# A hybrid decoder layer on eight cores: bf16 copies of the weights, waits inside instructions, and the convolution's root out of the mixed row

## The chip, the cores and the metric

One Trainium2 chip, all eight cores, each with its own sequence of the batch; the cores exchange nothing. The metric is the device time in microseconds of the slowest core. Engines: TensorE (PE; its weight loads are PEld in the profile), VectorE (DVE), ScalarE (ACT), GpSimd (POOL), SyncE (SP). The profile is of the slowest core.

## The reference

Per core a sequence of 4096 tokens with 1024 channels passes three sub-layers, each with a norm before it and a norm on its output, which is added to the residual:

```python
u = rmsnorm(h, norm_mix_pre); proj = u @ w_in
y_conv = short_conv_mixer(bg, cg, xin, conv_w)      # bg * causal conv of width 3 over cg * xin
y_att = nsa_mixer(...)   # 8 heads of 64: compressed + selected + window branch, gated
mixed = jnp.concatenate([rmsnorm(y_conv, norm_conv_out), rmsnorm(y_att, norm_attn_out)], axis=-1)
h = h + rmsnorm(mixed @ w_out, norm_mix_post)
...
h = h + rmsnorm(ox @ w_o_x, norm_x_post)            # cross attention, 4 heads of 256, 256 memory tokens
...
h = h + rmsnorm((jax.nn.silu(g) * up) @ w_down, norm_ffn_post)     # width 2816
```

The compressed branch scores 32-token blocks at a stride of 16; the sum of its probabilities over a group of four heads picks 16 blocks of 64 keys per query, on which the selected branch ("slc") attends. The window branch sees 512 keys.

## The kernel before, in words

**Tiling and order.** The sequence runs in 8 chunks of 512 tokens (tt: its four tiles of 128). `merged` (L235) writes one list of stages for all engines: each stage has a weight, attention of chunk c fills the stretch from c to c + 1, and the cross attention and the feed-forward part of chunk c are spread over the attention of chunk c + 1. Every engine then walks this same list and emits its part of each stage, so the list is each engine's program order. Chunk 7's cross attention and feed-forward stand alone at the end, chunk 0's attention (nearly) alone at the start.

**Attention of one chunk** (`attention_stages`, L110): transposes of u, eight projections with three rotations, the compression MLP ("hid"), values and gates ("vg"), twelve convolution products ("cproj"), the convolution's norm ("csum"), then the branches cmp, win and slc, each over 8 heads. `branch` (L94) emits score, then three tiles later the value product. A score (L582) goes to one of two PSUM banks (ring SC), ScalarE takes the exponential (L855) into one of four P buffers, GpSimd masks it where it must (L996 to L1004), and TensorE multiplies with the values (L601) into one of two banks (ring O). At a head's end VectorE reads the bank: clamp of the denominator (L1312), reciprocal (L1314), gate weight (L1316), and sums into YATT (L1322 to L1332) and into IMP, the importances. A "pick" (L1345 to L1361) finds the top 16 blocks for one token tile and one group of heads; four of each group are put between heads, group 0's in cmp (heads 4 to 7), group 1's in win (heads 0 to 3). A "bias" (L611, L862) transposes the result into the queries.

**The convolution's norm.** TensorE sums the squares of Y with a matrix of ones, which leaves the sum in all 128 partitions (L557); ScalarE takes the root (L845); VectorE the reciprocal (L1286) and the product of Y, gain and 1/root into MTC (L1291), four times. The first head of cmp waits on VectorE until all four are made.

**Norms.** ScalarE squares and sums (L746), GpSimd makes the mean (L969) and its power -1/2 (L971), VectorE scales.

**Weights.** All come from HBM in float32 and are cast to bf16 by GpSimd's DMA queue (L965): tiles of 128x2048, 512 KB as bf16, in two rings: A (3 buffers, 15 tiles per chunk, attention) and B (5 buffers, 46 tiles per chunk, the rest; 8 more for the memory at the start). Every chunk loads them all anew: 120 + 368 + 8 loads. A load is issued at the end of the stage that used its buffer last, in GpSimd's program order among masks and row sums. SyncE's queue moves x, the residual, stores, gains, and the rotated keys and queries (L1080, eight DMAs for each of three rotations).

**Waits.** Nearly each one is an instruction of its own (`wait_ge`) in front of the one that needs it, on all engines. `pe_bank` waits for the last reader of a PSUM bank, `pe_value` for each P tile.

Of the kernel before, what the change touches and what calls it, by code (L numbers as in the profile page):

```python
# [109 lines left out]
def attention_stages(c, n):  # L110
# [36 lines left out]
    between = [(1, (1.0, ("bias", c, 0)))] + [(i, (0.6, ("pick", c, 1, i))) for i in range(4)] + [(6, (1.0, ("bias", c, 1)))]  # L147
# [161 lines left out]
def lay_out(S, known):  # L309
# [17 lines left out]
    cols_d = din("cols", [128, 4])  # L327
    out_d = nc.dram_tensor("out", [S, D], F32, kind="ExternalOutput").ap()
# [11 lines left out]
    for use, n in slot_end.items():  # L340
        slot_ends.setdefault(n, []).append(use)

    es = ExitStack()
    with es:
# [17 lines left out]
        ident = sb("ident_s", [128, 128], BF16); ones = sb("ones", [128, 128], BF16)  # L362
# [24 lines left out]
        SUMS = sb("SUMS", [128, 48], F32); RS = sb("RS", [128, 48], F32); POWER = sb("POWER", [128, 1], F32)  # L387
# [4 lines left out]
        imp2 = sb("imp2", [128, 64], F32); wrk = sb("wrk", [128, 64], F32)  # L392
        mx = sb("mx", [128, 16], F32); nbq = [sb("nbq%d" % i, [128, 128], BF16) for i in range(4)]
        thr = sb("thr", [128, 1], F32)
# [10 lines left out]
        with st_v:  # L405
            ZCB = sb("ZCB", [128, 2, 514], F32, st_v); ZC = [ZCB[:, i, :] for i in range(2)]; Y = sb("Y", [128, 4, CH], F32, st_v)
            YSQ = sb("YSQ", [128, 4, CH], BF16, st_v); XIN = sb("XIN", [128, CH], F32, st_v)
            TAP = sb("TAP", [128, CH], F32, st_v); RB = XIN
        st_a = ExitStack()
        with st_a:  # L410
            YATT = sb("YATT", [128, 4, 512], F32, st_a); IMP = sb("IMP", [128, 2, 4, 64], F32, st_a)
            part = sb("part", [128, 4, 64], F32, st_a)
# [34 lines left out]

        def pe_weights(*stage):
# [10 lines left out]
        def pe_bank(r, *use):  # L459
            ps, before = r.take(*use)  # L460
            if before:
                pe.wait_ge(*ev.at("bank_read", *before))
            return ps

        def pe_turn(kind, c, tt):
            t = (kind, c, tt)
            r = front(tt) if kind in ("a", "ya") else B
            pt = pe_bank(r, "turn", *t)[:, :].bitcast(BF16)
# [6 lines left out]
            for k in range(4 if kind == "ya" else 8):  # L475
                ins = pe.transpose(pt[:, k * 128:(k + 1) * 128], ub[:, k * 128:(k + 1) * 128], ident[:])  # L476
            ins.then_inc(*ev.up("pe_turn", "turned", *t))

        def pe_hb(kv, hc):
# [4 lines left out]
            ps = pe_bank(SC, "hb", kv, hc)  # L484
            for m in range(16):
                ins = pe.matmul(ps[:, 0:1], w3[:, m, :], PES[:, kv * 16 + m:kv * 16 + m + 1], start=(m == 0), stop=(m == 15))
            ins.then_inc(*ev.up("pe_mm", "mm", "hb", kv, hc))
            pe_used("hb", kv, hc)

        def pe_proj(c, blk):  # L490
            slot, half = PROJ_SLOT[blk]
            pe_weights("proj", c, blk)
            pe.wait_ge(*ev.at("bank_read", "turn", "a", c, 3))
            w3 = v3(w_of(slot, c), 8, 256)
            ps = pe_bank(front(half), "proj", c, blk)
            for k in range(8):
                ins = pe.matmul(ps[:, :], w3[:, k, half * 128:(half + 1) * 128], UT[:, k, :], start=(k == 0), stop=(k == 7))  # L497
# [1063 lines left out]
```

## Time and profile before

| | |
|---|---|
| median of three runs | 3181.15 us (3177.8 to 3321.52) |
| the profiled execution | 3175.0 us, span 3174.0 us |
| the cores' spans in it | 3144.8 to 3174.0 us |
| TensorE / VectorE / ScalarE / GpSimd busy | 85% / 49% / 46% / 24% |
| mean granted clock of TensorE, core 6 | 0.898 |

Read the busy shares first, then the chain of work that ended last, then TensorE's waits, and only then single stretches of a chunk: chunks differ, because what is merged into them does.

### The profile page before, as it was taken

Reading aid. Unit: us, or ns where it says so; the run is one execution under the profiler, and the core shown is the slowest. Engines: PE = TensorE matmul, PEld = TensorE weight load, DVE = VectorE, ACT = ScalarE, POOL = GpSimd, SP = SyncE. Lnnn points to the kernel's source line nnn. Section 1 sums busy time; section 2 is a strip of 40 time slices with the busy share of each in tenths; the row PEclk is TensorE's granted clock in tenths of the full one; section 3 lists DMA queues with packets and bytes.
Section 4 is the critical chain, followed back from the end, with each engine's and each line's share of the span. In section 5 each row is a group of like instructions: output and inputs, shape, how many; then the busy total and the mean of one; then the engine's idle time right before and its main releaser. Section 6 shows DMA issues by size and latency. Waiting matters only on the chain.

```text
span 3174.0 us, 63968 instructions; the slowest of 8 cores (3144.8 to 3174.0 us)
## 1 busy us (share of the span) xinstructions
PE 2696.1 (85%) x17504; PEld 1364.5 (43%) x17504; DVE 1546.0 (49%) x3589; ACT 1464.7 (46%) x3029; POOL 768.4 (24%) x1857
## 2 busy tenths in 40 slices
PE   3676898988898888988899888998889988889687
PEld 1343344534453354534544355443554435544233
DVE  4455555455645446454465434554246552242443
ACT  1242364146512573247822587225882248841321
POOL 2132142133212312133221322123112131122121
PEclk8767779968998899998999899997999989999889
DMA  7636426935396437944297532974318652169477
GB/s 157 129 56 121 74 49 131 165 59 121 77 181 106 101 61 148 172 79 116 48 179 133 115 61 48 181 126 109 61 35 155 118 103 63 17 108 159 112 122 131
DMA packets 105001, 340.23 MB, mean 107 GB/s; under 512 B 15712, under 2 KB 24416, under 8 KB 104544
## 3 DMA queue, kind: packets, MB, share of 16 engines
q0 software_dynamic: 73600, 261.51, 48.8%
q1 hardware_dynamic: 31072, 74.63, 7.3%
q8 instruction: 170, 2.79, 0.3%
q14 instruction: 159, 1.30, 0.1%
HBM read 572.40 MB, written 16.78 MB: 186 GB/s over the span
## 4 chain that ended last, share of the span: by engine, by line
PE 67%; DVE 9%; issue 8%; ACT 7%; DMA 5%; POOL 3%; DVEq 1%; ACTq 0%; POOLq 0%; SPq 0%
PE psb L637 27%; PE pss L582 11%; PE psb L690 9%; PE pso L601 5%; ACT P L855 4%; DMA WA<-wa 4%; PE pss L549 2%; PE pso L549 2%; PE pss L497 2%; PE pso L497 2%; ACT junk L746 2%; PE psb L476 1%; DVE TH L1377 1%; POOL RS L971 1%; POOL P L1000 1%
## 5 line engine op out<-in xcount | busy, mean ns | idle before, releaser
L855 ACT ACTIVATE P<-pss 128x512 bf16<-128x512 f32 (+1 forms) x1728 | 873.8, 530 | 486.7 <-PE pss L582 434.3
L637 PE MATMUL psb<-UTBF,WB 128*128 128x512 bf16 x3328 | 821.2, 388 | 37.6 <-DVE AT L1410 26.0
L582 PE MATMUL pss<-QS,KE 128*128 128x512 bf16 (+3 forms) x1152 | 431.0, 376 | 93.0 <-ACT P L855 87.7
L637 PEld LDWEIGHTS psb<-UTBF,WB 128*128 128x128 bf16 x3328 | 315.2, 100 | 378.9 <-issue 74.6
L690 PE MATMUL psb<-WB,AT 128*128 128x512 bf16 x1408 | 384.1, 410 | 2.8 <-DVE UTBF L1417 2.5
L965 POOL DMA_DIRECT2D WB<-wb x368 | 208.9, 569 | 657.4 <-PE psb L637 493.9
L601 PEld LDWEIGHTS pso<-VV,P 128*128 128x128 bf16 x4224 | 272.2, 99 | 179.9 <-issue 37.4
L601 PE MATMUL pso<-VV,P 128*128 128x65 bf16 x4224 | 322.2, 196 | 10.8 <-POOL P L1000 9.5
L896 ACT ACTIVATE TH<-psb 128x512 f32<-128x512 f32 x176 | 104.7, 595 | 362.2 <-PE psb L637 361.7
L1000 POOL TENSOR_SCALAR_AFFINE_SELECT P<-P 128x128 bf16<-128x128 bf16 x512 | 164.4, 329 | 433.7 <-ACT P L855 427.3
L1377 DVE SCALAR_TENSOR_TENSOR TH<-psb,RS,gpost_s 128x512 f32<-128x512 f32 x160 | 119.6, 747 | 281.4 <-POOL RS L971 263.6
L1405 DVE SCALAR_TENSOR_TENSOR TH<-TH,psb 128x512 f32<-128x512 f32 x176 | 120.6, 685 | 224.3 <-ACT TH L896 224.1
L582 PE MATMUL pss<-QS,KW 64*128 64x128 bf16 (+1 forms) x480 | 167.9, 354 | 36.2 <-ACT P L855 25.3
L582 PEld LDWEIGHTS pss<-QS,KE 128*128 128x128 bf16 x1152 | 113.9, 99 | 195.0 <-issue 141.0
L690 PEld LDWEIGHTS psb<-WB,AT 128*128 128x128 bf16 x1408 | 128.1, 102 | 150.0 <-issue 45.3
L746 ACT ACTIVATE junk<-psb 128x512 bf16<-128x512 f32 x192 | 114.4, 596 | 137.3 <-PE psb L690 71.2
L965 POOL DMA_DIRECT2D WA<-wa x120 | 65.6, 547 | 428.8 <-PE pso L549 122.5
L1410 DVE SCALAR_TENSOR_TENSOR AT<-psb,TH 128x512 bf16<-128x512 f32 x176 | 121.3, 689 | 94.2 <-PE psb L637 90.7
L601 PE MATMUL pso<-VW,P 128*128 128x65 bf16 x1200 | 131.1, 214 | 37.1 <-POOL P L1000 27.7
L637 PE MATMUL psb<-WB,UTBF 128*128 128x512 bf16 x512 | 150.0, 391 | 3.6 <-DVE TH L1377 1.8
L1380 DVE TENSOR_TENSOR H<-H,TH 128x512 f32<-128x512 f32 x192 | 133.2, 694 | 20.3 <-DVE TH L1377 0.5
L971 POOL TENSOR_TENSOR RS<-SUMS,POWER 128x1 f32<-128x1 f32 x226 | 132.4, 586 | 34.8 <-POOL SUMS L969 1.3
(189 smaller groups left out, 3334.8 us busy)
## 6 DMA issues: line engine op xcount, KB each, us to landing
WB<-wb POOLq DMA_DIRECT2D x368, 512.0 KB, 6.3
WA<-wa POOLq DMA_DIRECT2D x120, 512.0 KB, 7.3
XT<-x SPq DMA_DIRECT2D x32, 512.0 KB, 7.3
H<-x SPq DMA_DIRECT2D x32, 512.0 KB, 5.0
out<-H SPq DMA_DIRECT2D x32, 512.0 KB, 2.9
gpost_s<-gpost SPq DMA_DIRECT2D x24, 512.0 KB, 8.6
WB<-wm POOLq DMA_DIRECT2D x8, 512.0 KB, 11.9
QS<-RO SPq DMA_DIRECT2D x128, 32.0 KB, 7.2
```

The lines of the kernel that those rows point to most:

```text
L497: ins = pe.matmul(ps[:, :], w3[:, k, half * 128:(half + 1) * 128], UT[:, k, :], start=(k == 0), stop=(k == 7))
L582: pe.matmul(ps[:, qs], lhsT, rhs, start=True, stop=True).then_inc(*ev.up("pe_score", "s", br, c, h, j))
L601: ins = pe.matmul(po[:, tt * n:(tt + 1) * n], pt[:, tt * 128:(tt + 1) * 128], v, start=(first and tt == lo), stop=(end and tt == hi - 1), ...
L637: ins = pe.matmul(ps[:, :], lhsT_of(k), rhs_of(k), start=(k == 0), stop=(k == 7), skip_group_check=True)
L690: ins = pe.matmul(ps[:, :], AT[:, 4 * u + k, tt * 128:(tt + 1) * 128], w3[:, k, :], start=(u == 0 and k == 0), stop=(u == 5 and k == nk - ...
L746: act.activation(out=junk[:, 0:n], in_=src, func=AF.Square, accum_out=SUMS[:, col:col + 1]).then_inc(*ev.up("act_square", "sumsq", *t))
L855: act.activation(out=pt[:, qs], in_=SC.of("s", br, c, h, j)[:, qs], func=AF.Exp, scale=0.125).then_inc(*ev.up("act_exp", "bank_read", "s", ...
L965: pool.dma_start(out=buf[:, :], in_=w_d[array][row]).then_inc(*ev.up("w%s_slot%d" % (name, n % len(W[name].bufs)), "w", *use, by=16))
L971: pool.tensor_tensor(RS[:, col:col + 1], SUMS[:, col:col + 1], POWER[:, :], ALU.pow).then_inc(*ev.up("pool_root", "rstd", *t))
L1000: ins = pool.affine_select(out=pt[:, d:d + 128], in_=pt[:, d:d + 128], pattern=[[1, 128]], compare_op=ALU.is_ge, fill=zero, base=0, channe ...
L1377: ins = dve.scalar_tensor_tensor(out=post[:, :], in0=src_of(hf), scalar=RS[:, col:col + 1], in1=gpost[:, hs], op0=ALU.mult, op1=ALU.mult)
L1380: dve.tensor_tensor(H[:, tt, hs], H[:, tt, hs], post[:, :], ALU.add).then_inc(*ev.up("dve_res", "res", i, c, tt, hf))
```

## The change

1. **Kept weights.** A second copy of the weights in HBM, in bf16. The first load of each tile is cast as before (of ring A those of chunks 0 and 1); after it SyncE stores the buffer to the copy (`sp_keep`; of ring A in chunk 1, of ring B in chunk 0), and all later loads (`pool_reload`) read the copy, still from GpSimd's queue. A load that overwrites a buffer whose tile is being stored waits for that store.
2. **Waits.** Where an instruction waits for one thing last, the wait stands in the instruction (`_wait_ge`) rather than before it, on TensorE for the first matmul of a group. Waits that an earlier one covers are dropped: P buffers on ScalarE, P tiles of unmasked values, repeated ones of stages.
3. **The convolution's root.** MTC holds Y times gain, unscaled, made in the convolution stage. The sum of squares becomes a column per token tile; GpSimd makes from it 1/(mean + eps) and the scaled eps for the attention half's norm and for the output norm, which undoes the missing scale of the row (`pool_csum`, `pool_unit`, `pool_pair`).
4. **Smaller edits.** The gates' (1 + tanh)/2 is made once by GpSimd; win and slc need no clamp instruction; a pick's multiply, add and memset are done for four tiles at once, its reduce and one of two outputs go; group 1's picks stand one head later, and so does its bias.

```diff
-    between = [(1, (1.0, ("bias", c, 0)))] + [(i, (0.6, ("pick", c, 1, i))) for i in range(4)] + [(6, (1.0, ("bias", c, 1)))]
+    between = [(1, (1.0, ("bias", c, 0)))] + [(1 + i, (0.6, ("pick", c, 1, i))) for i in range(4)] + [(7, (1.0, ("bias", c, 1)))]
...
+        def free_bank(ins, event):
+
+            if event:
+                ins._wait_ge(*ev.at(*event))
...
         def pe_csum(c):
-            ps = pe_bank(SC, "ysum", c)
+            ps, free = bank(SC, "ysum", c)
             pe.wait_ge(*ev.at("ysq", c, 3))
-            for ct in range(4):
-                ins = pe.matmul(ps[:, :], ones[:], YSQ[:, ct, :], start=(ct == 0), stop=(ct == 3))
+            for tt in range(4):
+                for ct in range(4):
+                    ins = pe.matmul(ps[:, tt:tt + 1], YSQ[:, ct, tt * 128:(tt + 1) * 128], ones[:, 0:1], start=(ct == 0), stop=(ct == 3),
+                                    skip_group_check=True)
...
-            pe.matmul(ps[:, qs], lhsT, rhs, start=True, stop=True).then_inc(*ev.up("pe_score", "s", br, c, h, j))
+            ins = pe.matmul(ps[:, qs], lhsT, rhs, start=True, stop=True).then_inc(*ev.up("pe_score", "s", br, c, h, j))
+            free_bank(ins, free)
...
-            pe.wait_ge(*ev.at("p", br, c, h, j))
...
+                if tt == lo and (masked(br, c, j) or tile in tiles(br, c)[-2:]):
+                    ins._wait_ge(*ev.at("p", br, c, h, j))
...
         def act_csum(c):
             act.wait_ge(*ev.at("mm", "ysum", c))
-            act.activation(out=RB[:, :], in_=SC.of("ysum", c)[:, :], func=AF.Sqrt, bias=EPSC, scale=1.0 / 512).then_inc(
-                *ev.up("act_root", "bank_read", "ysum", c))
+            if c > 0:
+                act.wait_ge(*ev.at("conv_mean", c - 1))
+            act.activation(out=SUMS[:, 44:48], in_=SC.of("ysum", c)[:, 0:4], func=AF.Copy).then_inc(*ev.up("act_ysum", "bank_read", "ysum", c))
...
-            pt, before = P.take(br, c, h, j)
-            if before:
-                act.wait_ge(*ev.at("pv", *before))
...
+        def pool_reload(name, n):
+
+            if n >= len(slot_order[name]) or cast_use(name, slot_order[name][n]):
+                return
+            use = slot_order[name][n]
+            buf, before = slot_of[use]
+            pool.wait_ge(*ev.at("w_used", *before))
+            if first_use(name, before):
+                pool.wait_ge(*ev.at("kept", *slot_source(name, before)))
+            array, row = slot_source(name, use)
+            pool.wait_ge(*ev.at("kept", array, row))
+            pool.dma_start(out=buf[:, :], in_=kept_d[array][row]).then_inc(*ev.up("kept_w%s_slot%d" % (name, n % len(W[name].bufs)), "w", *use, by=16))
...
+            pool.tensor_scalar(CONV[:, 0:4], SUMS[:, 44:48], 1.0 / 512, EPS, ALU.mult, ALU.add).then_inc(*ev.up("pool_conv", "conv_mean", c))
+            pool.tensor_tensor(CONV[:, 4:8], CONV[:, 0:4], POWER[:, 1:5], ALU.pow)._wait_ge(*ev.at("conv_mean", c)).then_inc(*ev.up("pool_conv", "conv_inv", c))
+            pool.tensor_scalar(CONV[:, 8:12], CONV[:, 0:4], EPS, None, ALU.mult).then_inc(*ev.up("pool_conv", "conv_eps", c))
+            pool.tensor_scalar(CONV[:, 12:16], CONV[:, 4:8], 1.0 / 512, None, ALU.mult)._wait_ge(*ev.at("conv_inv", c)).then_inc(*ev.up("pool_conv", "conv_factor", c))
+            pool.tensor_scalar(CONV[:, 16:20], CONV[:, 4:8], EPS, None, ALU.mult).then_inc(*ev.up("pool_conv", "conv_scaled", c))
...
+        def sp_keep(use):
+
+            name = "A" if use in slot_order["A"] else "B"
+            array, row = slot_source(name, use)
+            if array != "wm" and first_use(name, use):
+                sp.wait_ge(*ev.at("w", *use))
+                slot = slot_order[name].index(use) % len(W[name].bufs)
+                sp.dma_start(out=kept_d[array][row], in_=slot_of[use][0][:, :]).then_inc(*ev.up("keep%s_slot%d" % (name, slot), "kept", array, row, by=16))
...
-            for stage, *a in order:
+            for n, (stage, *a) in enumerate(order):
+                for use in slot_begin.get(n, ()):
+                    sp_keep(use)
...
+                dve.tensor_scalar(MTC[c % 2][:, ct, :], Y[:, ct, :], gcols[:, 32 + ct:33 + ct], None, ALU.mult)._wait_ge(*ev.at("bank_read", "conv", c, ct, 2)).then_inc(*ev.up("dve_conv", "mixed", c, ct))
-
-        def dve_csum(c):
-            dve.wait_ge(*ev.at("bank_read", "ysum", c))
-            dve.reciprocal(RB[:, :], RB[:, :]).then_inc(*ev.up("dve_rstd", "conv_rstd", c))
...
-            dve.tensor_reduce(thr[:, :], mx[:, 8:16], AX.X, ALU.min).then_inc(*ev.up("dve_pick", "pick", *t, 6))
```

## Rows read from the trace of the kernel before

**Rows 1.** The page's head and its busy time by engine
```profile
span 3174.0 us, 63968 instructions; the slowest of 8 cores (3144.8 to 3174.0 us)
...
PE 2696.1 (85%) x17504; PEld 1364.5 (43%) x17504; DVE 1546.0 (49%) x3589; ACT 1464.7 (46%) x3029; POOL 768.4 (24%) x1857
```

**Rows 2.** The cores: span and mean granted TensorE clock
```profile
core 6: 3174.0 us, clock 0.898
```

**Rows 3.** The page's chain that ended last, by engine
```profile
PE 67%; DVE 9%; issue 8%; ACT 7%; DMA 5%; POOL 3%; DVEq 1%; ACTq 0%; POOLq 0%; SPq 0%
```

**Rows 4.** Waits of TensorE: total us, times, longest us
```profile
PE pss L582 <- ACT P L855: 124.8, 249, 2.6
...
PE pso L510 <- DMA WA<-wa: 8.1, 5, 3.0
```

**Rows 5.** Stretches from each convolution's end: length, busy us by engine, clock, DMA share, GB/s
```profile
127.00:185.00 58.00, 37.10 (x186) 17.32 (x184) 41.12 (x154) 23.29 (x44) 16.44 (x37) 0.59 0.26 46
...
629.00:687.00 58.00, 46.99 (x184) 17.08 (x183) 34.87 (x118) 19.62 (x40) 13.96 (x33) 0.59 0.37 62
...
1342.00:1400.00 58.00, 51.00 (x276) 20.83 (x275) 36.76 (x128) 26.62 (x51) 15.32 (x36) 0.91 0.49 86
...
sum 464.00, PE 379.55 PEld 152.03 DVE 297.46 ACT 188.49 POOL 120.65; mean PE 47.44 PEld 19.00 DVE 37.18 ACT 23.56 POOL 15.08
```

**Rows 6.** Timeline of chunk 2 behind the convolution: start us, us, engine, line, operation
```profile
634.65 1.28 ACT L845 ACT_TABLE_LOAD   x1 [1.25 <-PE pss L557]
...
636.65 1.28 ACT L855 ACT_TABLE_LOAD   x1
636.73 3.35 DVE L1286 RECIPROCAL XIN<-XIN 128x512 f32<-128x512 f32 x1 [4.06 <-ACT XIN L845]
...
637.94 1.08 ACT L855 ACTIVATE P<-pss 128x512 bf16<-128x512 f32 x2
...
640.26 3.38 DVE L1291 SCALAR_TENSOR_TENSOR MTC<-Y,gcols_s,XIN 128x512 bf16<-128x512 f32 x4 [0.17 <-DVE XIN L1286]
...
643.74 0.16 DVE L1312 TENSOR_SCALAR den<-pso 128x4 f32<-128x4 f32 x1
```

**Rows 7.** Groups of VectorE by line: busy us, mean ns, idle before
```profile
L1328 DVE TENSOR_TENSOR IMP<-IMP,part 128x252 f32<-128x252 f32 x48 | 20.8, 433 | 5.0
...
L1273 DVE TENSOR_SCALAR TAP<-ZCB,cw_s 128x512 f32<-128x512 f32 x32 | 15.5, 485 | 0.0
```

**Rows 8.** Groups of GpSimd by line
```profile
L971 POOL TENSOR_TENSOR RS<-SUMS,POWER 128x1 f32<-128x1 f32 x226 | 132.4, 586 | 34.8 <-POOL SUMS L969 1.3 <-ACT P L855 0.5 <-ACT junk L746 0.4
...
L969 POOL TENSOR_SCALAR SUMS<-SUMS 128x1 f32<-128x1 f32 x226 | 51.1, 226 | 262.7 <-ACT junk L746 242.6 <-POOL SUMS L980 15.8
```

**Rows 9.** A group of TensorE's weight loads
```profile
L582 PEld LDWEIGHTS pss<-QS,KE 128*128 128x128 bf16 x1152 | 113.9, 99 | 195.0 <-issue 141.0
```

**Rows 10.** Timeline of chunk 2: the first and the last operation of a pick
```profile
656.06 0.22 DVE L1345 TENSOR_TENSOR imp<-IMP,pat_s 128x63 f32<-128x63 f32 x1
...
658.39 0.25 DVE L1361 TENSOR_SCALAR nbq<-imp,thr 128x64 bf16<-128x64 f32 x1
```

**Rows 11.** The page's DMA queues: packets, MB, share of 16 engines
```profile
q0 software_dynamic: 73600, 261.51, 48.8%
q1 hardware_dynamic: 31072, 74.63, 7.3%
```

**Rows 12.** Timeline of chunk 1's compression stage: loads, rotated queries, the late matmul
```profile
283.41 1.17 POOL L965 DMA_DIRECT2D WA<-wa  x2
...
291.94 5.00 SPq L1080 DMA_DIRECT2D QS<-RO  x8
...
302.88 2.04 PE L510 MATMUL pss<-KC,WA 128*128 128x64 bf16 x16 [15.26 <-DMA WA<-wa]
```

**Rows 13.** The chain around 1427 us, a handoff to TensorE: start us, us, what
```profile
1426.58 0.50 ACT P L855
1427.08 0.14 issue
```

More of the change, by code:

```diff
@@ L341, in lay_out @@
         slot_ends.setdefault(n, []).append(use)
+    slot_begin = {}
+    for n, stage in enumerate(order):
+        for ring_name, use in slots_of(stage):
+            if use not in [u for us in slot_begin.values() for u in us]:
+                slot_begin.setdefault(n, []).append(use)
+    first_uses = {}
+    for ring_name in ("A", "B"):
+        for use in slot_order[ring_name]:
+            source = slot_source(ring_name, use)
+            if source[0] == "wa" and use[1] == 0:
+                continue
+            first_uses.setdefault(source, use)
     es = ExitStack()
@@ L503, in pe_hid @@
             w3 = v3(w_of("w1", c, kv, hc), 16, 128)
-            ps = pe_bank(front(hc), "hid", c, kv, hc)
+            ps, free = bank(front(hc), "hid", c, kv, hc)
             if hc == 0:
@@ L526, in pe_ck @@
         def pe_ck(c):
-            ps = pe_bank(SC, "ck", c)
+            ps, free = bank(SC, "ck", c)
             pe.wait_ge(*ev.at("hidden", c, 0, 1))
@@ L564, in pe_score @@
             qs = slice(lo * 128, hi * 128)
-            ps = pe_bank(SC, "s", br, c, h, j)
+            ps, free = bank(SC, "s", br, c, h, j)
             if first:
@@ L587, in pe_value @@
             if first:
-                pe_bank(O, "o", br, c, h)
+                _, free = bank(O, "o", br, c, h)
+                if free:
+                    pe.wait_ge(*ev.at(*free))
                 if br == "cmp":
@@ L633, in pe_group @@
         def pe_group(use, stage, part, lhsT_of, rhs_of):
-            ps = pe_bank(B, *use) if part == 0 else B.bufs[B.place[use]]
+            ps, free = bank(B, *use) if part == 0 else (B.bufs[B.place[use]], None)
             for k in (2 * part, 2 * part + 1):
                 ins = pe.matmul(ps[:, :], lhsT_of(k), rhs_of(k), start=(k == 0), stop=(k == 7), skip_group_check=True)
+                if k == 0:
+                    free_bank(ins, free)
             if part == 3:
@@ L685, in pe_down @@
             nk = 4 if u < 5 else 2
-            ps = pe_bank(B, "down", c, hf, tt) if u == 0 else B.bufs[B.place["down", c, hf, tt]]
-            pe.wait_ge(*ev.at("at", c, 4 * u + nk - 1))
+            ps, free = bank(B, "down", c, hf, tt) if u == 0 else (B.bufs[B.place["down", c, hf, tt]], None)
+            if hf == 0 and tt == 0:
+                pe.wait_ge(*ev.at("at", c, 4 * u + nk - 1))
             w3 = v3(w_of("down", c, hf, u), 4, 512)
@@ L1025, in gpsimd_program @@
                     pool_score(*a)
+                elif stage == "vg" and a[1] == 3:
+                    pool.tensor_scalar(GT[:, :, :], GT[:, :, :], 0.5, 0.5, ALU.mult, ALU.add)._wait_ge(*ev.at("vv", a[0], 3)).then_inc(*ev.up("pool_gates", "gates", a[0]))
+                elif stage == "csum":
+                    pool_csum(*a)
                 elif stage == "out" and a[3:] == [1, 3]:
```

325 lines of the change are left out of this document (171 added, 154 removed).

## The prediction

> **What bounds the kernel now.** I read the head of the page and the cores first. The profiled execution spans 3174.0 us on core 6 (3175.0 us as timed), TensorE is busy 85% of it and the next engine, VectorE, 49% [rows 1]. So TensorE bounds the kernel, but with two losses: 478 us without a matmul (3174.0 - 2696.1), and a mean granted clock of 0.898 [rows 2]. The clock has two levels, 1.2 and 2.4 GHz, so (1 - 0.898) x 2 x 3174 = 647 us were spent at the lower one. Then the chain that ended last [rows 3]: 67% of it is TensorE, 9% VectorE, 7% ScalarE, 5% DMA, and 8% (about 254 us) is "issue", time between a release and the start of the released instruction. Last, the waits of TensorE [rows 4]: scores wait for an exponential to read their bank, 249 times and 124.8 us; weights of ring A that come late show as 8.1 us in five waits there, and one long one of 15.26 us [rows 12]. The DMA queues are therefore not the bound, though the weights take half of them [rows 11].
>
> The stretches table [rows 5] cuts out the 58 us that begin where each chunk's convolution ends. In the eight together TensorE idles 464 - 379.6 = 84.4 us; 20.9 us of it in chunk 0 (clock 0.59) and 11.0 us in chunk 2 (0.59), but 7.0 us in chunk 4 (0.91). In the early chunks VectorE sets the pace there (41.1 us busy in chunk 0 with a gap behind each dependent step); later TensorE has feed-forward matmuls to fill in.
>
> **The change, part by part.**
>
> *Root out of the mixed row.* In chunk 2 [rows 6] ScalarE loads a table at 634.65, takes the root, loads the table back at 636.65, and its first exponential runs at 637.94. VectorE does a reciprocal of 3.35 us and four products of 3.38 us in all, and only then reads the first compressed head, at 643.74. The new row is scaled by the post norm, so the root becomes a per-token column: root, its table load, reciprocal and four products go (the load back stays, since the sine's table is in before it). The four products come back as a tensor_scalar from Y, 485 ns each by the like row [rows 7], inside the convolution stage where a matmul group of another engine covers them (1.9 us a chunk; without cover it would be 15.5 us in all). GpSimd gets five operations on four columns a chunk. The nearest rows are its 226 ns and 586 ns ones [rows 8]: about 1.5 us, ahead of the first mask, beside the first exponential. TensorE's sum is 16 one-column products with 16 weight loads of about 99 ns [rows 9] for four wide ones: about +0.6 us a chunk, +5 us. What is won on the path: the exponential starts 1.7 us earlier (0.7 of root and 1.28 of table less a copy of 0.2) and VectorE is free when head 0's value is there. That is 4 us in chunk 2, about 6 us each in chunks 0 and 1 (little else fills TensorE there), 2 us in chunk 3, 1 us in each of chunks 4 to 7: 22 us, net of the sum 17 us. Bounds: 7 us (12 of chunks 0 and 1 less 5) to 49 us (8 x 6.7, the reciprocal and the products whole, less 5).
>
> *Picks.* One pick of a token tile runs from 656.06 to 658.64, 2.6 us [rows 10]. After the change the multiply, the add and the memset are done once for four tiles (about 430 ns each by the 128x252 row [rows 7]), the reduce and the second tensor_scalar are gone. Four picks fall from 10.3 us to about 2.3 + 3 x 1.3 = 6.2 us: 4 us a group, 8 us a chunk, 64 us of VectorE. On the path it counts where VectorE leads: 8 us each in chunks 0 and 1, 5 in chunk 2, 4 in chunk 3, 2 in each later one: 33 us. Bounds 16 and 64 us. The clamp of the denominator goes in two branches: 128 x (0.16 + about 0.1 of gap) [rows 6], on the path in chunks 0 and 1 alone: 6 us. Moving the second group's picks and bias one head later costs nothing so long as slc starts after them; the bias has window heads 0 to 6 ahead of it now, 0 to 7 then.
>
> *Weights kept.* 496 tiles are loaded. Queue 0 takes 48.8% of the span for them, so 1549 / 496 = 3.1 us of all sixteen engines for one cast tile; queue 1, which casts nothing, needs 7.3% for 74.63 MB, so 1.6 us for a tile's 0.52 MB [rows 11]. After: 84 casts (15 + 15 of ring A, 46 of B, 8 of memory) x 3.1 + 412 reloads x 1.6 + 61 stores x 1.6 = 1020 us, for 1549 us. From chunk 2 on that takes away most of TensorE's weight waits: I take 12 us, the 8.1 us of that row and half as much for ring B, which has no such row [rows 4]. Chunk 1 pays: there [rows 12] loads issued at 283.41 landed only for the matmuls of 302.88, 15.26 us of idle, all still casts; now a load also waits until the tile before it has been stored, and SyncE comes to that store only behind eight DMAs of the rotated queries (5.0 us at 291.94). GpSimd stands at that wait, with the row sums of the output norm and the masks queued behind it. I take 10 us lost there (0 to 40: three such waits of SyncE's 5 us each with landing and a colder clock). Sum: 2 us won, -30 to +20. GpSimd still issues 496 loads, so its issue time stays.
>
> *Waits folded into instructions.* Per attention tile, 1728 of them, one wait each of the score and the exponential is folded, one of the exponential is dropped, and the value's is folded or dropped: some 6900 fewer instructions, and more elsewhere. Where TensorE streams, this is worth nothing: its sequencer runs ahead. Where it stalls, the handoff from the exponential's end to the next matmul is 0.14 us [rows 13]. Nothing here shows a folded wait. From below: 0. From above: the whole 8% issue, 254 us. Nearer is the share that a separate wait can have in a handoff: about a third of 0.14 us, 0.05 us, on the roughly 500 stalls of TensorE (25 us) and as much again for VectorE's and ScalarE's dependent steps on the chain (about 400, 20 us). I take 45 us.
>
> On VectorE the Trainium skill ("VectorE: DVE Perf Modes", section "Rules for kernel authors") speaks against this part: it advises to minimise the number of operations and not of semaphores. By that rule VectorE's share of the 20 us would be near nothing, and the sum some 15 us smaller; no run here yet separates the two.
>
> *The clock.* The idle taken away is about 17 + 33 + 6 + 2 + 45 = 103 us of 478. If 100 of the 647 us at the lower clock go with it, the matmuls in them run in half the time; 67% of the chain is theirs: 100 x 0.5 x 0.67 = 33, say 30 us. Bounds 0 and 80.
>
> **Sum.** 17 + 33 + 6 + 2 + 45 + 30 = 133 us off 3175 is 3042 us. The median of the runs shown is 3181.15, 6 us above the profiled one, so I predict 3048 us, 4.2% less.
>
> **Rivals.**
> - *Hidden after all* (20%): TensorE streams matmuls in its busy 2696 us whatever the others do. Late chunks give nothing, folded waits nothing, and only chunks 0 and 1 shorten (6 + 8 + 3 us each, 34 us). Time 3147 us. For it: in chunk 4's stretch TensorE idles just 7 us of 58. Against it: the idle and the low clock of chunks 0 to 3 are large and follow VectorE.
> - *More than I take* (10%): handoffs shorten everywhere (100 us) and the clock comes back in the early chunks (70 us). Time 2960 us.
> - *The stores bind* (5%): in chunks 0 and 1 each reuse of a slot waits for a store that SyncE issues late, 2 us on each of the 61 stores, 120 us in all; with the rest of the sum left, 3168 us. For it: the 15.26 us wait [rows 12]. Against it: ring B has five slots and its tiles are used slowly there.
> - *Weight loads come out from under the matmuls* (6%, the other side): a wait inside the first instruction of a group could keep its weight load from being run ahead. A load is 99 ns [rows 9]. On 1728 scores and as many first matmuls of values and weight groups, that is up to 340 us; from 1340 exposed loads (133 us) on the gain is gone, and all 3456 would give 3048 + 342 = 3390 us; with two thirds of them, 3276 us. Against it: in the trace now, satisfied waits stand between groups and loads run ahead all the same.
>
> A second rule of the Trainium skill bears on the new tensor_scalar ("SBUF — State Buffer", section "SBUF: two separate sides"): while VectorE runs a fast-mode SBUF-to-SBUF operation, GpSimd cannot write the descriptors of its own DMAs. By it each of the 32 new operations could hold a load by its own 0.49 us, 16 us at most if all met one; queue slots cover this, and no row here shows such a hold.
>
> **Chances and range.** My forecast has 59% (3000 to 3110), more 10%, hidden 20%, stores 5%, weight loads 6%. The two ends left out are below 2960 (5%) and above 3155 (the stores, the weight loads and a tail of hidden, 14%): range 2960 to 3155. About 2% (64 us, so 3117 us) is what a measurement of this kernel can tell from no change. Faster: 59 + 10 + a little of hidden = 70%; within: 24%; slower than 3245: 6%.
>
> **What would show it.** Right: no reciprocal of 128x512, and two table loads a chunk instead of three; VectorE's first compressed head within 5 us of the sum; queue 0 at about 29% and queue 1 at about 10%; TensorE idle near 370 us; clock near 0.91; handoff from exponential to matmul near 0.09 us. Wrong: weight loads of TensorE starting only after the matmul before has ended; waits on ring A in chunk 1 above 30 us; handoffs still 0.14 us. The prediction is wrong as a whole if idle falls and busy time rises by as much, as then the matmuls bound and not the chain.

## The result and the profile after

| | before | after |
|---|---|---|
| undisturbed executions | 3176.2 to 3181.15 us | 3016.68 and 3017.05 us |
| ratio | | 0.9492, 95% interval 0.9464 to 0.9519 |
| profiled execution, its span | 3175.0, 3174.0 us | 3017.05, 3016.0 us |

The change makes the kernel 5.1% faster, about 161 us. In four of the six executions of the new kernel one die (cores 0 to 3 or 4 to 7) ran at a granted clock of 0.77 to 0.85; times and ratios here leave such executions out, and where few are left the slowest core of each undisturbed die, of all executions, stands beside them. The same kernel, measured again on another occasion beside three variants, gave 0.9512 (0.9489 to 0.9536), undisturbed times 3015.99 to 3029.58 us. On the 17 undisturbed dies of both occasions its slowest core took 3004.9 to 3028.5 us, 3015.8 on average.

The page of the new kernel: head, busy time, DMA queues, chain by engine. It answers to [rows 1, 3, 11].

```profile
span 3016.0 us, 50888 instructions; the slowest of 8 cores (2990.6 to 3016.0 us)
...
PE 2587.6 (86%) x17285; PEld 1324.8 (44%) x17600; DVE 1454.4 (48%) x3185; ACT 1446.2 (48%) x3020; POOL 789.6 (26%) x1906
...
q0 software_dynamic: 73600, 261.51, 31.1%
q1 hardware_dynamic: 39856, 106.62, 10.2%
...
PE 66%; ACT 12%; DVE 7%; issue 6%; DMA 5%; POOL 3%; SPq 1%; DVEq 0%; POOLq 0%; ACTq 0%; another core or an unknown queue 0%
```

Queue 0 holds the engines for 31.1% of the span and no longer 48.8%, queue 1 for 10.2%. "Issue" on the chain falls from 8% to 6%. This trace lacks 315 of the 17,600 matmul records, so its idle time of TensorE reads too high. The repeat of the same kernel has them all, and stands at 12,765 instructions fewer than before:

```profile
span 3015.0 us, 51203 instructions; the slowest of 8 cores (2995.2 to 3015.0 us)
...
PE 2613.1 (87%) x17600; PEld 1323.1 (44%) x17600; DVE 1453.3 (48%) x3185; ACT 1446.2 (48%) x3020; POOL 788.9 (26%) x1906
```

Idle is 3015.0 - 2613.1 = 402 us where it was 478. Busy fell by 83 us, although the new kernel has 96 matmuls more (12 in each of the eight sums of squares; before there are 17,504). So about half of the gain is idle time and half is shorter busy time. The granted clock rose from 0.898 [rows 2] to 0.918, that is from 647 to (1 - 0.918) x 2 x 3016 = 495 us at the lower level. With TensorE busy 86% of them, the 152 us fewer would give back 152 x 0.86 / 2 = 65 us; this is an estimate, and it accounts for most of the 83.

Waits of TensorE in the new kernel (total us, times, longest), answering to [rows 4]:

```profile
PE pss L627 <- ACT P L919: 87.4, 153, 2.8
...
PE pss L541 <- DMA WA<-wa: 17.1, 1, 17.1
...
PE pso L541 <- DMA WA<-wa: 16.2, 2, 8.9
...
PE pso L541 <- DMA WA<-kept_a: 5.6, 1, 5.6
```

Scores wait for an exponential 153 times for 87.4 us, where it was 249 times for 124.8. Ring A's weights, late by 15.26 us at one place in chunk 1 before [rows 12], are now late by 33 in three waits (17.1 and 16.2). The chain around 1396 us (start, us, what) shows the handoff of [rows 13] again, now at 0.05 us:

```profile
1395.98 0.49 ACT P L919
1396.52 0.39 PE pss L627
```

From 1395.98 + 0.49 to 1396.52 is 0.05 us. That is no single case: over all scores that waited for an exponential, the median from its end to the score's start is 0.135 us before (263 of them) and 0.047 us in the new kernel (160).

Behind chunk 2's convolution [rows 6] the timeline (start, us, engine, line, operation) is now:

```profile
622.79 0.51 PEld L599 LDWEIGHTS pss<-ones,YSQ 128*128 128x128 bf16 x16 [0.28 <-DVE MTC L1379]
622.85 0.54 PE L599 MATMUL pss<-ones,YSQ 128*128 128x1 bf16 x16
...
623.54 0.17 ACT L912 ACTIVATE SUMS<-pss 128x4 f32<-128x4 f32 x1 [0.86 <-PE pss L599]
623.73 1.28 ACT L919 ACT_TABLE_LOAD   x1
...
624.22 1.04 POOL L1057 TENSOR_TENSOR CONV<-CONV,POWER 128x4 f32<-128x4 f32 x1
...
625.03 1.67 ACT L919 ACTIVATE P<-pss 128x512 bf16<-128x512 f32 x3
...
626.86 2.31 POOL L1089 TENSOR_SCALAR_AFFINE_SELECT P<-P 128x512 bf16<-128x512 bf16 x4
...
627.54 0.40 PE L649 MATMUL pso<-VCMP,P 128*128 128x128 bf16 x4 [0.62 <-POOL P L1089]
...
628.26 0.16 DVE L1402 TENSOR_SCALAR den<-pso 128x4 f32<-128x4 f32 x1 [5.72 <-PE pso L649]
```

The sum's 16 one-column products take 0.54 us in all, one table load is left of two, there is no wide reciprocal, and VectorE comes to the first head 5.4 us after the sum's start; before, the same operation stood at 643.74, 10.2 us after the sum started at 633.54. Over the eight chunks it is 4.9 to 8.0 us where it was 10.2 to 14.5. GpSimd's five new operations do cost something here: they run from 623.94 to 626.17, a DMA issue follows, and the first mask starts only at 626.86, 1.2 us after the first exponential has ended; TensorE's first value product waits 0.62 us for it (1.7 us in chunk 1).

Over the eight stretches of [rows 5], cut at the new ends of the convolution:

```profile
618.00:676.00 58.00, 47.96 (x292) 21.42 (x294) 32.92 (x115) 26.82 (x58) 22.41 (x59) 0.91 0.46 128
...
sum 464.00, PE 405.24 PEld 179.21 DVE 255.40 ACT 216.54 POOL 160.92; mean PE 50.65 PEld 22.40 DVE 31.93 ACT 27.07 POOL 20.12
```

TensorE idles 58.8 us there for 84.4 before, VectorE is busy 42 us less, and in chunk 2 the clock is 0.91 for 0.59. That is only 26 us of idle time gained. Where the rest lies shows in when each chunk's sum of squares starts (first matmul of the norm's sum in each trace; "end" is the span):

```
chunk        0      1      2      3       4       5       6       7      end
before     131.8  360.5  633.5  984.6  1346.0  1715.9  2107.4  2513.5  3174.0
after      128.6  357.4  622.8  944.6  1290.3  1640.9  2004.5  2386.3  3016.0
no copies  125.6  334.8  592.5  920.1  1274.6  1627.4  2000.5  2386.7  3019.6
no folds   135.6  369.6  640.9  979.6  1338.7  1701.0  2079.5  2481.3  3129.7
```

By chunk 2's sum the new kernel is only 10.7 us ahead; the other 147 us come after it, 16 to 31 us per chunk. The last two rows are experiments, read below.

### The profile page after: what moved, and what is told of

It is laid out like the page before. It is cut to its first block, busy times and chain, and to the rows that moved or that the text cites. A ratio compares the mean times of both kernels' runs of the same rounds, so it can differ in the third digit from the quotient of the medians.

```text
span 3016.0 us, 50888 instructions; the slowest of 8 cores (2990.6 to 3016.0 us)
## 1 busy us (share of the span) xinstructions
PE 2587.6 (86%) x17285; PEld 1324.8 (44%) x17600; DVE 1454.4 (48%) x3185; ACT 1446.2 (48%) x3020; POOL 789.6 (26%) x1906
## 3 DMA queue, kind: packets, MB, share of 16 engines
q0 software_dynamic: 73600, 261.51, 31.1%
q1 hardware_dynamic: 39856, 106.62, 10.2%
## 4 chain that ended last, share of the span: by engine, by line
PE 66%; ACT 12%; DVE 7%; issue 6%; DMA 5%; POOL 3%; SPq 1%; DVEq 0%; POOLq 0%; ACTq 0%; another core or an unknown queue 0%
PE psb L695 27%; PE psb L760 10%; PE pss L627 9%; ACT P L919 7%; PE pso L649 5%; ACT junk L818 3%; PE pss L588 3%; PE pso L588 3%; DMA WA<-wa 2%; PE pss L526 2%; PE pso L526 2%; DVE TH L1463 1%; PE psb L500 1%; POOL RS L1047 1%; POOL P L1093 1%
## 5 line engine op out<-in xcount | busy, mean ns | idle before, releaser
L695 PE MATMUL psb<-UTBF,WB 128*128 128x512 bf16 x3238 | 798.9, 385 | 30.8 <-DVE AT L1492 16.3
L627 PE MATMUL pss<-QS,KE 128*128 128x512 bf16 (+3 forms) x1063 | 395.7, 376 | 77.2 <-ACT P L919 63.6
L760 PE MATMUL psb<-WB,AT 128*128 128x512 bf16 x1354 | 352.9, 392 | 5.2 <-issue 2.7
L1042 POOL DMA_DIRECT2D WB<-kept_b x322 | 182.1, 566 | 601.2 <-PE psb L695 462.4
L1405 DVE RECIPROCAL den<-pso 128x4 f32<-128x4 f32 x128 | 22.9, 179 | 270.0 <-PE pso L649 269.6
```

Source lines behind the costliest of these rows:

```text
L627: ins = pe.matmul(ps[:, qs], lhsT, rhs, start=True, stop=True).then_inc(*ev.up("pe_score", "s", br, c, h, j))
L695: ins = pe.matmul(ps[:, :], lhsT_of(k), rhs_of(k), start=(k == 0), stop=(k == 7), skip_group_check=True)
L760: ins = pe.matmul(ps[:, :], AT[:, 4 * u + k, tt * 128:(tt + 1) * 128], w3[:, k, :], start=(u == 0 and k == 0), stop=(u == 5 and k == nk - ...
L1042: pool.dma_start(out=buf[:, :], in_=kept_d[array][row]).then_inc(*ev.up("kept_w%s_slot%d" % (name, n % len(W[name].bufs)), "w", *use, by=16))
```

## The experiments

Seven runs undo one part of the change in the new kernel: all folds, the folds of one engine (three runs), the copies, the root, the picks. Four others vary when tiles are stored or which, and one is the new kernel once more. Ratios are to the kernel before; 0.001 is 3.2 us.

**All folded waits separate again** (`no_fold`; 7938 more instructions; waits that the change dropped stay dropped). Everywhere:

```diff
-            act.activation(...func=AF.Exp, scale=0.125)._wait_ge(*ev.at("s", br, c, h, j)).then_inc(...)
+            act.wait_ge(*ev.at("s", br, c, h, j))
+            act.activation(...func=AF.Exp, scale=0.125).then_inc(...)
```

> The changed kernel with each folded wait put back as an instruction in front of its own (all four engines); waits that were dropped stay dropped. The changed kernel stands at a ratio of 0.949 to the one before, 161 us. The prediction's theory: folding was taken at 45 us and some of the clock's 30 us hangs on it, so this kernel comes to about 3017 + 55 = 3072 us (0.967), with the handoff from an exponential to the next score back at 0.14 us. Rival, from the trace of after, where the late chunks gained 16 to 31 us each and the handoff fell from 0.14 to 0.05 us: folding carries most of the gain, and this kernel is at 3110 us or more (0.979). Second rival, the Trainium skill's advice to minimise operations and not semaphores (VectorE: DVE Perf Modes): no change at all, 3017 us.

Measured: 0.9853 (0.9828 to 0.9878), span 3129.7 us, so this part is worth 0.9853 - 0.9492 = 0.036, some 115 us (108 against the repeat's 0.9512; the slowest cores of ten undisturbed dies stand 114 us above those of the new kernel). Its page and its waits:

```profile
PE 2635.8 (84%) x17285; PEld 1350.2 (43%) x17600; DVE 1452.7 (46%) x3185; ACT 1449.8 (46%) x3020; POOL 789.5 (25%) x1906
...
PE 66%; issue 9%; ACT 9%; DVE 8%; DMA 4%; POOL 3%; DVEq 0%; SPq 0%; ACTq 0%; POOLq 0%
```

```profile
PE pss L629 <- ACT P L929: 119.1, 232, 2.9
```

"Issue" is 9%, where it was 8% before the change, and scores wait 232 times. With as many matmul records as the first trace after (17,285), TensorE is idle 494 us against 428 and busy 48 us longer: of the 114 us between the spans 65 are idle time and 48 longer busy time, at a clock of 0.903 against 0.918. A dependent pair on VectorE, the denominator and its reciprocal, shows the price of one separate wait; no_fold first, then the new kernel:

```profile
648.68 0.16 DVE L1439 TENSOR_SCALAR den<-pso 128x4 f32<-128x4 f32 x1
648.95 0.18 DVE L1441 RECIPROCAL den<-den 128x4 f32<-128x4 f32 x1
649.24 0.17 DVE L1445 SCALAR_TENSOR_TENSOR wgt<-den,GT 128x4 f32<-128x4 f32 x1
```

```profile
637.14 0.15 DVE L1402 TENSOR_SCALAR den<-pso 128x4 f32<-128x4 f32 x1
637.32 0.18 DVE L1403 RECIPROCAL den<-den 128x4 f32<-128x4 f32 x1
637.53 0.17 DVE L1406 SCALAR_TENSOR_TENSOR wgt<-den,GT 128x4 f32<-128x4 f32 x1
```

Starts 0.27 and 0.29 us apart against 0.18 and 0.21: 0.08 to 0.09 us per step. The Trainium skill ("VectorE: DVE Perf Modes", section "Rules for kernel authors") says to minimise operations, not semaphores; for a wait that is an instruction of its own, these rows and the next run do not bear that out.

**One engine's folds undone** (`nofold_pe`, `nofold_dve`, `nofold_act`). The edit is the one above for that engine alone; on TensorE it is

```diff
-            return ps, (("bank_read", *before) if before else None)
+            if before:
+                pe.wait_ge(*ev.at("bank_read", *before))
+            return ps, None
```

and the same for the wait of a value's first matmul on P.

> Only TensorE's folded waits are separate instructions again (bank free ahead of a score, exponential done ahead of a value). Undoing all folds gave 0.985 of before, about 113 us over the new kernel. If the gain sits where TensorE stalls (0.09 us on each of some 500 stalls, with the clock it brings back), this run alone gives about 45 to 60 us: near 3070 us, and the handoff from exponential to score is 0.14 us again. If the gain is in VectorE's and ScalarE's dependent steps, it stays within 20 us of 3017.

> Only VectorE's folded waits are separate again. By the prediction's split (20 of 45 us for VectorE and ScalarE, times the 113 / 45 by which the whole was too small) it gives some 25 to 40 us: near 3050 us, with dependent steps 0.27 us apart where the new kernel has 0.20. By the rule that semaphores on VectorE cost nothing: within 10 us of 3017.

> Only ScalarE's folded waits are separate again, the one of each exponential on its score among them (1728). If the exponential's own start is on the chain (score, exponential, score of the bank behind it), each stall costs about 0.05 to 0.09 us more: 25 to 50 us, near 3055 us. If ScalarE has slack between exponentials: within 10 us of 3017. The three runs together should give about 113 us; clearly more or less would mean that the waits cover each other.

Measured: TensorE 0.958 (0.9553 to 0.9608), +28 us over 0.9492; VectorE one undisturbed time, 3048.36 us, +31; ScalarE 0.9619 (0.9557 to 0.9682), +40, with undisturbed times of 3055.54 and 3070.68. The slowest cores of the undisturbed dies, seven in each run, say much the same with less scatter: TensorE +33 us (3042 to 3062 us), VectorE +30 (3042 to 3050), ScalarE +36 (3042 to 3070). Together about 100 of the 115 us; what is left is GpSimd's folds, which were not undone alone, or the error of the three. In the chain of nofold_pe the handoff from exponential to score is 0.14 us again:

```profile
1426.33 0.61 ACT P L921
1426.94 0.14 issue
1427.07 0.27 PE pss L629
```

while the chain of nofold_act has 0.05 us at that place:

```profile
1447.42 0.50 ACT P L927
1447.91 0.05 issue
1447.96 0.61 PE pss L627
```

The same over all stalls of a trace, as the median time in us from the end of what was waited for to the start of what waited (nofold_dve by core 4, of its undisturbed die):

```
                        before  new    nofold_pe  nofold_dve  nofold_act  no_fold
score on exponential    0.135   0.047  0.135      0.046       0.046       0.136
exponential on score    0.082   0.023  0.022      0.023       0.082       0.082
VectorE on TensorE      0.094   0.024  0.024      0.094       0.025       0.094
```

So a handoff's price lies with the engine that receives it: 0.09 us on TensorE, 0.06 on ScalarE, 0.07 on VectorE; each run raises its own row and no other, and every engine of the loop score, exponential, value, VectorE's sum receives some. No engine's share is near nothing. The expectation that TensorE has most of it missed (28 to 33 us for 45 to 60); VectorE and ScalarE came out within what was expected of them (25 to 40 and 25 to 50).

**All weights cast again, no copies** (`no_keep`; `cast_use` always true, `sp_keep` and its waits gone).

> The changed kernel with all 496 weight tiles cast from float32 in each chunk and no copy stored or read; all else as changed. The prediction's theory: the copies are worth 2 us (12 us of weight waits gone from chunk 2 on, 10 us lost in chunk 1), so 3019 us (0.950). Rival A: stores cost more than they give (waits of 33 us in chunk 1 for 16 us before, and a chain through kept_b stores of 22 us at 507 to 557 us), so without them the kernel is faster, about 2990 us (0.941). Rival B: with the rest faster, the dense stages now ask for weights faster than casts come (97% of DMA time was taken there already), so without the copies it is 3050 us or more (0.960). Chunk starts in the trace tell the two apart: the start of chunk 2's cmp stage (622.85 us in the changed kernel) against the length of the later chunks.

Measured: undisturbed 3014.72 and 3020.63 us, the same as with copies; no interval. The slowest cores of six undisturbed dies average 3008.1 us (2998.0 to 3019.6), 8 us below those of the new kernel: the copies gain nothing, and may cost some 8 us. Queue 0 is at 52.1% of its span. But this small net hides two terms of about 30 us. In the table above it is 30.3 us ahead of the new kernel by chunk 2's sum, and loses all of that by chunk 7's. The loss of the new kernel is in chunk 1's compression stage; its timeline (stores by SyncE L1189, moves of rotated queries L1180, casts L1029):

```profile
274.33 4.99 SPq L1180 DMA_DIRECT2D QS<-RO  x8
279.41 20.13 SPq L1189 DMA_DIRECT2D kept_a<-WA  x4
280.12 0.63 POOL L1029 DMA_DIRECT2D WA<-wa  x1 [13.52 <-DMA kept_a<-WA]
289.91 2.04 PE L541 MATMUL pss<-KC,WA 128*128 128x64 bf16 x16 [17.14 <-DMA WA<-wa]
292.03 0.53 POOL L1029 DMA_DIRECT2D WA<-wa  x1 [11.28 <-DMA kept_a<-WA]
```

GpSimd stands 13.52 us at a store that SyncE issues only after eight moves; the cast leaves 10 us before the matmul that wants it. Between the sums of chunks 0 and 1 TensorE waits 34.0 us for ring A, without copies 17.9 (17.2 before the change): these 16 us are most of the 20 that the kernel without copies wins there. The gain comes late, and not on this core alone: from chunk 5's sum to chunk 6's the eight cores of the kernel without copies take 369 to 373 us, those of the new one 362 to 366. After 600 us the kernel without copies has 15.1 us of TensorE's waits on weights, the longest of them

```profile
PE psb L695 <- DMA WB<-wb: 6.4, 1, 6.4
```

and the new one has none; and its matmuls from chunk 2's sum on are busy 2176 us, those of the repeat 2156 us, with equal counts and a clock 0.01 to 0.02 higher in five of the six stretches between the sums and the end.

**SyncE's place in the queue** (`early_keep`), beside the repeat (`again`). A store is taken one ring slot earlier in SyncE's order, at the stage (`keep_at`) at which the use one before it in its ring begins:

```diff
-                for use in slot_begin.get(n, ()):
+                for use in keep_at.get(n, ()):
                     sp_keep(use)
```

> The new kernel, unchanged, beside the three below on the same chip: about 0.949 of before, near 3017 us.

> SyncE comes to each store one ring slot earlier in its order, so it is less often behind the eight moves of the rotated queries. If the 22 to 30 us that the kept weights lose in chunks 0 to 2 come from SyncE's place in the queue, as the prediction has it, the sum of chunk 2 starts some 10 to 20 us earlier than at 622.9 and the end is near 3000 us. If they come from the bytes of the stores, or if SyncE now waits earlier for a tile's landing and holds the moves behind it, nothing changes or it gets worse (3010 to 3040 us).

Measured: again 0.9512 (0.9489 to 0.9536), early_keep 0.947 (0.9442 to 0.9499). Its waits on ring A in the same stretch are

```profile
PE pss L548 <- DMA WA<-wa: 15.2, 1, 15.2
PE pso L548 <- DMA WA<-wa: 7.6, 2, 7.4
PE pss L560 <- DMA WA<-wa: 3.3, 1, 3.3
```

26 us for 34. Chunk 2's sum starts at 611.4 us (622.8 and, in the repeat, 617.8), and the span is 3007.6 us against 3015.0. The direction is that of the mechanism, the size at the low end of what was expected; the two intervals overlap, and six undisturbed dies average 7 us below those of the new kernel, so a gain of some 7 us is likely and not shown. In its timeline four stores still stand in a row for 20 us and GpSimd still waits 10.71 us at one: what is left may be the landing of the store and then of the load, as ring A has only three buffers; no run shows that.

**Stores a chunk or two later** (`late_21`: A's in chunk 2, B's in chunk 1; `late_22`: both in chunk 2).

```diff
-            if source[0] == "wa" and use[1] == 0:
+            if source[0] == "wa" and use[1] < 2 or source[0] == "wb" and use[2 if use[0] == "out" else 1] < 1:
                 continue
...
-            return first_use(name, use) or slot_source(name, use)[0] == "wa" and use[1] == 0
...
+            return first_use(name, use) or array == "wa" and chunk < 2 or array == "wb" and chunk < 1
```

In late_22 the two `< 1` are `< 2`.

> Ring A's tiles are stored in chunk 2 instead of 1, ring B's in chunk 1 instead of 0; 15 more casts of A and 46 of B. If stores cost only where little else covers them, chunk 0 wins back the 20 us that it loses against the kernel without copies (sum of chunk 1 near 338 us) and chunk 1 pays part of it again: end near 3000 us. If a store costs the same wherever it stands, the loss moves a chunk on and the end stays within 8 us of 3017.

> Both rings' tiles are stored in chunk 2, and reloads begin in chunk 3 (15 more casts of A, 92 of B). If the loss is one of the early chunks alone, the sum of chunk 2 starts near 593 us as without copies, chunk 2 pays little, and chunks 3 to 7 win the 28 us that they win now against all casts: end near 2990 us. If a store costs the same in chunk 2, the 30 us are lost there: end near 3017 us.

Measured: 0.9638 (0.9575 to 0.9701) and 0.9559 (0.9476 to 0.9641), neither better than the new kernel, late_21 40 us above the repeat (0.9638 - 0.9512), late_22 15. The early chunks did win as expected (chunk 1's sum at 332.0 and 339.1 us for 353.4 in the repeat), and later ones paid more than that. The stretches from chunk 2's sum to chunk 3's, late_21 and then the repeat:

```profile
603.50:976.30 372.80, 316.13 (x1881) 154.22 (x1881) 178.62 (x396) 152.13 (x326) 96.77 (x237) 0.84 0.72 165
```

```profile
617.80:941.20 323.40, 288.01 (x1883) 145.91 (x1883) 179.26 (x396) 151.80 (x326) 96.53 (x236) 0.94 0.42 132
```

49 us longer, 28 of them busier TensorE at a clock of 0.84 for 0.94. This core and its neighbour are the extreme; on the other six cores of late_21 the stretch takes 344 to 356 us, against 321 to 325 on all eight of the repeat. TensorE's two longest waits in it are

```profile
PE pso L500 <- DVE UA L1248: 10.6, 1, 10.6
PE pss L553 <- DMA WA<-kept_a: 8.5, 1, 8.5
```

where the second is a reload behind a store (what makes VectorE late for the first stays open). So "the loss is one of the early chunks alone" falls: moving a store moves the loss, and matmuls at the lower clock add to it.

**Ring B kept only** (`early_b`: early_keep, with ring A cast every time; `first_uses` skips "wa").

> As early_keep (SyncE one slot earlier), and of the two rings only B's 46 tiles are kept; ring A's 15 a chunk are cast each time. If the loss of chunk 1 is that loads of ring A wait for the stores of ring A, the 7.6 + 3.3 us left there go, the sum of chunk 2 starts near 600 us, and three quarters of the later gain of 28 us stay: end near 2998 to 3005 us, just ahead of early_keep's 3009. If ring A's copies are worth more later than they cost, or the loss is in ring B's stores: 3010 to 3025 us.

Measured: 0.9483 (0.9448 to 0.9518), fastest 3006.59 us: no different from early_keep. Chunk 1's sum starts at 336.8 us (early_keep 349.6), TensorE waits 16.7 us for ring A and not 26: the loss of chunk 1 is ring A's stores. But at chunk 2's sum, 607.5 us, only 3.9 of the 12.8 us are left, with 12 us of waits for casts of ring A in between. By their undisturbed dies, no variant beats the new kernel by more than about 8 us.

**The root back in the row** (`old_root`): ones 128x128, four wide products, ScalarE's root, VectorE's reciprocal and four products behind the sum.

```diff
+            dve.reciprocal(RB[:, :], RB[:, :])._wait_ge(*ev.at("bank_read", "ysum", c)).then_inc(*ev.up("dve_rstd", "conv_rstd", c))
...
+            for ct in range(4):
+                dve.scalar_tensor_tensor(out=MTC[c % 2][:, ct, :], in0=Y[:, ct, :], scalar=gcols[:, 32 + ct:33 + ct], in1=RB[:, :], ...)
```

> The changed kernel with the convolution's root, reciprocal and scaled products as before (and the wide sum of squares); its waits folded as the rest. The prediction's theory: 17 us on the path and some clock, 3040 us (0.956), the loss mainly in chunks 0 to 2 (14 of 17 us). Rival, as chunks 0 and 1 gained only 3 us in the changed kernel: they are not bound there by VectorE, and the loss is spread over the late chunks or is under 8 us (3025 us, 0.952).

Measured: one undisturbed time, 3048.08 us, +31. The slowest cores of four undisturbed dies average 3040.0 us (3033 to 3047), +24, which is the better figure and still rough.

**Picks one by one** (`old_pick`): multiply, add, memset, reduce and two outputs for each tile, picks a head earlier; the clamps stay out.

```diff
+            dve.tensor_reduce(thr[:, :], mx[:, 8:16], AX.X, ALU.min)...
...
+            dve.tensor_scalar(nbq[tt][:, 0:64], imp2[:, :], thr[:, :], 1.0, ALU.is_ge, ALU.subtract)...
+            dve.tensor_scalar(nbq[tt][:, 64:128], imp2[:, :], thr[:, :], 1.0, ALU.is_ge, ALU.subtract)...
```

> The changed kernel with the picks as before: multiply, add and memset for each token tile, the reduce and both outputs, and group 1's picks and bias one head earlier. The prediction's theory: 33 us on the path and some clock, 3060 us (0.962), half of it in chunks 0 and 1. Rival: 64 us of VectorE's time come back but lie beside TensorE's matmuls, under 12 us (3029 us, 0.953).

Measured: 0.9554 (0.9515 to 0.9592), 13 to 20 us above the two measurements of the new kernel (18 by six undisturbed dies); VectorE is busy 1490.3 us against 1454.4. Neither the clamp of the denominator nor the waits that the change dropped altogether were undone alone.

## Why the prediction was right, and where its steps missed

Forecast 3048 us, 4.2% less, range 2960 to 3155; measured 3017 us, 5.1% less. Each undo below includes the clock that the part brings, which the prediction had as a term of its own, so the fair comparison is its term times 133 / 103:

| term | forecast | with clock | measured by undoing |
|---|---|---|---|
| root | 17 | 22 | about 24 (31 by one whole time) |
| picks | 33 | 43 | 13 to 20 |
| clamps | 6 | 8 | not tried |
| kept weights | 2 | 3 | 0 to -8 (some -30 early, +20 to +30 late) |
| folded waits | 45 | 58 | about 115 |
| sum | 103 | 133 | about 145 to 160 (161 measured) |

The undoings leave up to 15 us for the clamps, the dropped waits and their own error. That the total came within 31 us owes something to luck: the folds were taken 57 us too small, the picks some 25 too large, and the range was wide enough for both.

- **Folded waits: right mechanism, half the size.** The step "0.05 us, on the roughly 500 stalls of TensorE (25 us) and as much again for VectorE's and ScalarE's dependent steps on the chain (about 400, 20 us)" missed in its price and in how much of it lies on VectorE and ScalarE. A separate wait cost 0.09 us at a handoff to TensorE, 0.06 on ScalarE and 0.07 to 0.09 on VectorE, not 0.05. ScalarE's folds alone are worth 36 to 40 us and VectorE's about 30, where both together had 20 (26 with the clock). TensorE's 25 us (32 with the clock) met the 28 to 33 measured, but by luck: 0.09 us on the some 430 stalls that the trace of before has would be 39 us even without the clock, so not every stall lies on the path.
- **The clock: too small.** 100 us fewer at the lower clock were assumed; it was 152 (647 to 495), and TensorE's busy time fell by 83 us and not by 30. Idle fell by some 76 us, less than the 103 of the sum; the shorter busy time made up for it. The formula's 67% and 100 us were both low; the estimate of 65 us from the granted clock lies inside the bound of 80, the whole fall of 83 just outside.
- **Picks: too large.** A later pick takes 1.24 us (644.40 to 645.64) and was costed at 1.3, and VectorE got 36 us shorter by this part; but what of it lies on the path was put at 33 us and is at most 20. "8 us each in chunks 0 and 1" took VectorE to lead throughout a group; but chunk 2's sum comes only some 5 us later in old_pick than in the new kernel (615.8 us for 611.8 and, in the repeat, 610.4, averages of the eight cores), and the rest of the difference arises after it.
- **Root: about right in size, 22 with the clock for some 24.** Table load, reciprocal and products went as said, and chunk 2's first head came 5.4 us after the sum's start (within 5 was forecast; 4.9 to 8.0 over the chunks). GpSimd's operations were put at 1.5 us with nothing behind them; they take 2.2 us and hold the first mask in chunks 0 to 2. TensorE's sum was costed at +0.6 us a chunk from 99 ns weight loads; the 16 loads take 0.51 us in all, and the sum got shorter (1.02 us or more before for its wide products).
- **Kept weights: net about right, parts not.** "10 us lost there" was 16 us more of waits between the sums of chunks 0 and 1, and 25 to 30 us by chunk 2's sum; "12 us won" was 15 us of waits and another 20 us of busy time at a lower clock. That the two nearly cancel is luck. The 12 us came from a row of ring A and a guess for ring B; the waits on weights after 600 us were 11.3 us before, half of them one wait of ring B (5.7 us). SyncE's place behind the moves was named and is where the trace has it, but the earlier store takes only 8 us out of the waits. The prediction listed "waits on ring A in chunk 1 above 30 us" as a sign against it; that sign is there (34.0 us), and this step fell with it, though the total held.
- **Where in time.** The prediction gave most of the root and the picks to chunks 0 to 3. There the gain is real (without copies 41.0 us by chunk 2's sum) but the stores take 25 to 30 of it, and the measured gain lies in chunks 2 to 7, where folds and the clock act at every attention tile: in the table the distance of no folds grows from 18.1 us at chunk 2 to 113.7 at the end.
- **Signs.** Queue 0 31.1% (29 forecast), queue 1 10.2% (10), clock 0.918 (0.91), idle 402 us (370), handoff 0.05 us (0.09).
- **Rivals.** "Hidden after all" (3147) fell: folds gave 20 us between the sums of chunks 6 and 7, where TensorE idles 29 of 382 us, and 5 us between those of chunks 0 and 1. "Stores bind" (3168) fell as a whole; stores did hold three loads for 8 to 14 us, not all 61 for 2 us. Weight loads did not come out from under the matmuls: before, TensorE loaded weights with no matmul running for 19.1 us in all, in the repeat of the new kernel for 4.6; and of the 1728 loads for scores 326 and 298 began only after every earlier matmul had ended.

## What to carry to other kernels

Price a separate wait at what its handoff shows in the chain, on the receiving engine, and count receivers on all engines of the loop; with several hundred stalls it was worth more here (some 115 us) than the operations taken out (some 40). Where the granted clock is below 1, idle time taken away can come back a second time as shorter busy time: here 76 us of the one came with 83 of the other, and in no_fold 65 with 48. A copy that is written once and read six or seven times costs when it is written: a ring of three buffers whose tiles must be stored before reuse turned waits of 18 us into 34, and moving the stores moved the loss.

## What the runs showed that was not expected

- A wait inside an instruction cut the handoff to TensorE from 0.14 to 0.05 us, two thirds of it, and the price follows the receiving engine (nofold_pe 0.14, nofold_act 0.05; ScalarE 0.08 to 0.02, VectorE 0.09 to 0.02).
- Reading bf16 copies does shorten the landing of a tile (medians of ring B: 3.9 us for a reload in the new kernel, 7.0 us for a cast in the one without copies), and queue 0 holds the engines a third less, but the kernel ends no earlier for it.
- GpSimd's power on four columns takes 1.04 us, on one column 586 ns [rows 8]; in chunk 2 the mask of the first exponential starts late behind it and the operations that follow it, and TensorE waits 0.62 us.
- Two ways to store later that shortened the early chunks by 14 to 21 us each made the kernel slower: chunk 2 of late_21's slowest core ran at a clock of 0.84.
